# Expert layers: rows of the first two blocks gathered straight into their tiles, the gather of all rows behind the second block

## The diff under test

For the first two blocks of each expert layer the slots are not used. VectorE builds two small one-hot matrices `early_rows` (tokens x 128) from the number that each token has within its expert, TensorE multiplies `xn` by them straight into the rows of these blocks, and ScalarE (block 0) and VectorE (block 1) write them into `xe`. The products of block 1's rows stand around the transposition of block 0. The one-hot of all slots is written during block 0, and the gather of all 512 rows with its copies to `xs` stands behind the out product of block 1; block 2 and those after it take their tiles from `xs` as before. The key rows and the products for the state-space tables move behind block 0's out product. In the first layer the chunks have other places of the ring, and GpSimd clears `toep` and `xn` in the middle of its table work. One of the products that keep TensorE running before the gather (`run_on`, 5 with 512 columns) is gone in the first layer, and is 3 in the second.

```diff
-        place((0, n), (4, 5, 1, 2, 3, 0, 1, 2)[n] if n < 8 else (n - 8) % 3)
+        place((0, n), (1, 2, 0, 4, 5, 3, 1, 2, 0, 3)[n] if n < 10 else (1, 2, 0)[(n - 10) % 3])
...
@@ TensorE, experts(l)
-                run_on(6, 5, res[:, 0, 0:512])
+                if l == 1:
+                    run_on(6, 3, res[:, 0, 0:512])
+
+                pe.wait_ge(xn_ok, 4 * l + 4)
+                pe.wait_ge(perm_ok, PERM_ALL[0] * l + 1)
+                for k in range(KD):
+                    for t in range(NT):
+                        ins = mm(bank[k // 2][:, (k % 2) * P:(k % 2 + 1) * P], xn[:, t, k:D:KD], early_rows[:, 0, t, :],
+                                 start=(t == 0), stop=(t == NT - 1))
+                    if k % 2:
+                        ins.then_inc(xs_ps, 1)
...
-                for k in range(KD):
-                    if k >= 4:
-                        pe.wait_ge((xs_act, xs_dve)[k % 2], 4 * l + (k - 4) // 2 + 1)
-                    for t in range(NT):
-                        ins = mm(bank[k % 4][:, :], xn[:, t, k:D:KD], perm[:, t, :], start=(t == 0), stop=(t == NT - 1))
-                    ins.then_inc(xs_ps, 1)
-                pe.wait_ge(xs_act, 4 * (l + 1))
-                pe.wait_ge(xs_dve, 4 * (l + 1))
+                def second_rows(h):
+                    for k in range(4 * h, 4 * h + 4):
+                        for t in range(NT):
+                            ins = mm(bank[(1, 6)[h]][:, (k % 4) * P:(k % 4 + 1) * P], xn[:, t, k:D:KD], early_rows[:, 1, t, :],
+                                     start=(t == 0), stop=(t == NT - 1))
+                    ins.then_inc(xs_ps, 1)
+                def all_rows():
+                    pe.wait_ge(perm_ok, PERM_ALL[l])
+                    for k in range(KD):
...
+                        for t in range(NT):
+                            ins = mm(bank[k % 4][:, :], xn[:, t, k:D:KD], slot_rows[l][:, t, :], start=(t == 0), stop=(t == NT - 1))
+                        ins.then_inc(xs_ps, 1)
...
                     if b == 0:
-                        pe.wait_ge(routed, 2 * l + 2)
-                        key_rows().then_inc(key_ps, 1)
-                        if l == 0:
-                            pe.wait_ge(raw_in, 64)
-                            pe.wait_ge(fold_ok, 7)
-                            for m in range(2):
-                                read_weights(m)
+                        pe.wait_ge(perm_ok, PERM_ALL[0] * l + 2)
+                        second_rows(0)
                     pe.wait_ge(hg_ok, n + 1)
                     turn_hidden().then_inc(t_ps, 1)
+                    if b == 0:
+                        second_rows(1)
...
                     for h in range(2):
                         product(extra + [v_of(V_AT[l, e][0]) for e in ours], TILE, h).then_inc(y_ps, 1)
+                    if b == 0:
+                        ...
+                        key_rows().then_inc(key_ps, 1)
+                        ...
+                    if b == 1:
+                        all_rows()
@@ ScalarE, experts(l)
-                for k in range(0, KD, 2):
-                    act.wait_ge(xs_ps, KD * l + k + 1)
-                    a.activation(xs[:, k, 0:SLOTS], bank[k % 4][:, :], ACT.Copy, ...).then_inc(xs_act, 1)
+                for part in range(CHUNKS):
+                    act.wait_ge(xs_ps, XS_ALL * l + part + 1)
+                    for k in (2 * part, 2 * part + 1):
+                        ins = a.activation(xe[:, k, :], bank[part][:, (k % 2) * P:(k % 2 + 1) * P], ACT.Copy, ...)
+                    ins.then_inc(xe_ok, 1)
@@ VectorE, block loop
-                    if b + 1 < NBLK[l]:
+                    if b == 0:
+                        spread(l)
+                        second_rows()
+                        ...
+                    elif 1 < b < NBLK[l] - 1:
                         take(b + 1)
...
+                    if b == 1:
+                        all_rows()
+                        take(2)
```

More of the change, by code:

```diff
@@ L282, in trunk @@
         cnt3, ord3, own3, spare = [by_three(k) for k in range(4)]
-        pick3 = xT[:, 4, 0:108].rearrange("p (m q b) -> p m q b", m=3, q=3)
-        top3, own32 = xT[:, 5, 0:12], xT[:, 6:7, 0:NEXP]
+        pick3 = xT[:, 0, 64:172].rearrange("p (m q b) -> p m q b", m=3, q=3)
+        top3, own32 = xT[:, 1, 64:76], xT[:, 2:3, 64:64 + NEXP]
         pick_part = route_tmp[:, :]
@@ L350, in trunk @@
         TABLE_AT = {}
+        early_rows = yrow[:, 0:2 * NT * P].rearrange("p (b t c) -> p b t c", b=2, t=NT)
+        placed = prod2[:, :, :, :].rearrange("p t r e -> p t (r e)")
+        slot_rows = [slot_w(4)[:, 0:NT * SLOTS].rearrange("p (t s) -> p t s", t=NT),
+                     xT[:, 4:8, :].rearrange("p k t -> p (k t)").rearrange("p (t s) -> p t s", t=NT)]
+        XS_EARLY, XS_ALL = 6, 6 + KD
+        PERM_ALL = [4, 9]
         for n in range(NQ):
@@ L437, in trunk @@
         block = ctx.enter_context(nc.Block())
-        tiles_in = lambda l, b: len(BLOCKS[l][b]) + SPARE[l]
+        tiles_in = lambda l, b: (CHUNKS, 2)[b] if b < 2 else len(BLOCKS[l][b]) + SPARE[l]
         def xe_count(l, b):
@@ L505, in experts @@
                 if l == 0:
-                    for n in range(2, 4):
-                        sp.wait_ge(proj_ps, 2 * (4 + n))
+                    for n in range(2):
+                        sp.wait_ge(proj_ps, 2 * (6 + n))
                         load_chunk(0, n)
@@ L511, in experts @@
                         load_expert_v(0, e)
-                    for n in range(4, 6):
-                        sp.wait_ge(mix_ps, 2 * (n - 3))
+                    for n, needs in ((5, 2), (2, 4)):
+                        sp.wait_ge(mix_ps, needs)
                         load_chunk(0, n)
-                    for n in range(2):
+                    for n in (3, 4):
                         load_chunk(0, n)
@@ L716, in read_tables @@
             def read_tables():
[L719 to L722, removed]
+                pool.wait_ge(h_ps, hid_done(0, 1, 0))
                 pool.wait_ge(read0_ok, 2)
@@ L736, in read_tables @@
                             c.link(ins)
+                    if l == 1:
+                        pool.wait_ge(xs_ps, XS_ALL)
+                        c.mark(g.memset(toep, 0.0))
+                        g.memset(xn[:, :, :], 0.0).then_inc(zero_ok, 1)
                 ins.then_inc(read_ok, 1)
@@ L952, in experts @@
                 act.preload_act_table_set("silu_and_others")
-                for k in range(0, KD, 2):
-                    act.wait_ge(xs_ps, KD * l + k + 1)
-                    a.activation(xs[:, k, 0:SLOTS], bank[k % 4][:, :], ACT.Copy, scale=gains[:, 1 + 2 * l, k:k + 1]).then_inc(xs_act, 1)
+                for part in range(CHUNKS):
+                    act.wait_ge(xs_ps, XS_ALL * l + part + 1)
+                    for k in (2 * part, 2 * part + 1):
+                        ins = a.activation(xe[:, k, :], bank[part][:, (k % 2) * P:(k % 2 + 1) * P], ACT.Copy, scale=gains[:, 1 + 2 * l, k:k + 1])
+                    ins.then_inc(xe_ok, 1)
                 for b in range(NBLK[l]):
@@ L967, in experts @@
                         first_read_table()
+                    if b == 1:
+                        for k in range(0, KD, 2):
+                            act.wait_ge(xs_ps, XS_ALL * l + XS_EARLY + k + 1)
+                            a.activation(xs[:, k, 0:SLOTS], bank[k % 4][:, :], ACT.Copy, scale=gains[:, 1 + 2 * l, k:k + 1]).then_inc(xs_act, 1)
                 act.wait_ge(routed, 2 * l + 2)
@@ L1325, in route @@
                 dve.wait_ge(pos_ps, l + 1)
-                c.mark(v.tensor_copy(pos[:, :, :], bank[5][:, 0:2 * NEXP].rearrange("p (t e) -> p t e", t=NT)))
-                c.link(v.tensor_copy(cnt[:, :], bank[5][:, 2 * NEXP:3 * NEXP]))
-                c.link(v.tensor_tensor_scan(cum, ones[:, 0:NEXP], cnt[:, :], 0.0, ALU.mult, ALU.add))
-                c.link(tt(base[:, :], cum, cnt[:, :], ALU.subtract))
-                c.link(tt(slot_all[:, :, :], pos[:, :, :], base[:, :].unsqueeze(1).to_broadcast((P, NT, NEXP)), ALU.add))
@@ L1331, in chosen @@
-                def chosen(src, row):
-                    for t in range(NT):
[L1334 to L1352, removed]
+                pos_in = bank[5][:, 0:2 * NEXP].rearrange("p (t e) -> p t e", t=NT)
@@ new lines, in route, with early @@
+                c.link(stt(out=placed[:, :, 0:NEXP], in0=pos_in, scalar=1.0, in1=sel[:, :, :], op0=ALU.add, op1=ALU.mult))
+                dve.wait_ge(consts, 5 + l)
+                def early(b, first, lo, numbers):
+                    some = numbers.shape[-1]
+                    dst = early_rows[:, b, :, lo:lo + some * TILE].rearrange("p t (q c) -> p t q c", c=TILE)
+                    for t in range(NT):
+                        ins = tt(dst[:, t], iota_slot[:, first:first + TILE].unsqueeze(1).to_broadcast((P, some, TILE)),
+                                 bc(numbers[:, t, :], (P, some, TILE)), ALU.is_equal)
+                        if t < NT - 1:
```

(115 more changed lines are left out.)

## What the kernel has to compute

```python
grp = jnp.argmax(grp_logits, axis=-1)
...
top_v, top_i = lax.top_k(in_grp, MOE_TOPK)
...
for e in range(N_EXPERTS):
    a, v = jnp.split(xt @ w_e_in[e], 2, axis=-1)
    y = y + gate[:, e:e + 1] * ((jax.nn.silu(a) * v) @ w_e_out[e]).astype(f32)
```

## Where the time went without the edit

| | before |
|---|---|
| time, median of 3 runs | 899.29 us (898.62 to 899.47) |
| profiled execution: its time, its span | 902.52 us, 900.7 us |
| TensorE busy | 734.8 us (82% of the span) |
| mean over the span, all transfers | 260 GB/s |
| VectorE reads the counts of the experts, first and second expert layer | at 261.56 and 634.97 us |
| first hidden product of the two expert layers | at 286.60 and 657.83 us |
| SyncE issues the first expert-in chunk after the preloaded ones | at 294.65 and 661.15 us |

### Profiler output for the unedited kernel

The page is one execution under the profiler, slowest core; times in us unless marked ns, Lnnn a source line. Parts: engine busy times, 40 slices in busy tenths (PEclk is TensorE's granted clock), DMA queues, the critical chain, the costliest instruction groups (busy, mean ns, idle before and its releaser), DMA issues. The chain is left out here.

```text
span 900.7 us, 11211 instructions
## 1 busy us (share of the span) xinstructions
PE 734.8 (82%) x4407; PEld 383.3 (43%) x4407; DVE 304.0 (34%) x752; ACT 137.9 (15%) x277; POOL 171.8 (19%) x323
## 2 busy tenths in 40 slices
PE   3999979899987974788788657999969767777794
PEld 3888657765454311344343245446622211122121
DVE  2255165422172116243453289024541111111113
ACT  2112314313120100000000221102201000000001
POOL 5010024200071599200004446100000000000000
PEclk9999989999978988888898786998989988889898
DMA  7843220002890899999999950567059999999961
GB/s 239 292 145 137 93 94 1 1 1 94 328 278 0 339 409 410 409 408 380 411 407 403 396 183 3 224 257 267 1 225 409 409 410 409 408 409 409 409 261 48
DMA packets 82633, 234.51 MB, mean 260 GB/s; under 512 B 19216, under 2 KB 19344, under 8 KB 82448
## 3 DMA queue, kind: packets, MB, share of 16 engines
q1 hardware_dynamic: 82576, 233.73, 67.8%
HBM read 232.67 MB, written 1.05 MB: 259 GB/s over the span
## 5 line engine op out<-in xcount | busy, mean ns | idle before, releaser
L1986 PE MATMUL bank<-ring_w,xe 128*32 128x512 f32 (+1 forms) x1200 | 150.5, 628 | 21.0 <-DMA ring_w<-in_w_expert_in 11.4
L2027 PE MATMUL bank<-ring_v,act_gT 128*32 128x512 f32 (+1 forms) x600 | 99.3, 815 | 69.3 <-DMA ring_v<-in_w_expert_out 66.5
L1986 PEld LDWEIGHTS bank<-ring_w,xe 128*32 128x32 f32 x1200 | 35.7, 113 | 120.0 <-issue 93.4
L2027 PEld LDWEIGHTS bank<-ring_v,act_gT 128*32 128x32 f32 x600 | 24.0, 144 | 131.1 <-issue 130.4
L1630 DVE TENSOR_TENSOR act_g<-act_a,bank 128x256 f32<-128x256 f32 x19 | 8.0, 421 | 209.4 <-ACT act_a L960 209.3
L606 POOL TENSOR_TENSOR rstd<-msq,neghalf 128x2 f32<-128x2 f32 x5 | 3.5, 701 | 376.2 <-DVE msq L1033 376.2
L2035 PE MATMUL bank<-yrow,iota_slot 128*128 128x512 f32 x152 | 74.9, 617 | 0.2 <-issue 0.2
L1913 PE MATMUL bank<-xT,ring_w 128*128 128x256 f32 x320 | 73.5, 394 | 1.8 <-issue 1.5
L1913 PEld LDWEIGHTS bank<-xT,ring_w 128*128 128x128 f32 x320 | 63.2, 198 | 11.6 <-issue 1.9
L2183 PE MATMUL bank<-ring_w,xn 128*128 128x512 f32 x128 | 57.7, 609 | 0.0
L747 POOL TENSOR_TENSOR s5tmp<-rot_c,rot_f 128x128 f32<-128x128 f32 x64 | 27.0, 452 | 120.9 <-PE bank L2021 119.6
(11 more groups left out here) (413 smaller groups left out, 953.4 us busy)
## 6 DMA issues: line engine op xcount, KB each, us to landing
ring_w<-in_w_expert_in SPq DMA_DIRECT2D x32, 2048.0 KB, 18.3
ring_v<-in_w_expert_out SPq DMA_DIRECT2D x64, 1024.0 KB, 14.6
ring_w<-in_w_expert_in SPq DMA_DIRECT2D x40, 1536.0 KB, 20.3
ring_w<-in_w_in_even SPq DMA_DIRECT2D x7, 2048.0 KB, 9.1
ring_w<-in_w_glu SPq DMA_DIRECT2D x4, 2048.0 KB, 16.1
ring_w<-in_w_out_even SPq DMA_DIRECT2D x2, 2048.0 KB, 8.0
ring_w<-in_w_expert_in SPq DMA_DIRECT2D x4, 1024.0 KB, 18.9
res<-in_x SPq DMA_DIRECT2D x8, 128.0 KB, 2.9
```

Of the source, the lines that this page charges most:

```text
L1986: ins = mm(bank[0][q * rows:(q + 1) * rows, :], xe[:, k, q * rows:(q + 1) * rows], w(k), start=(k == 0), stop=(k == KD - 1))
L2027: ins = mm(bank[2 + h][q * rows:(q + 1) * rows, :], act_gT[:, k, q * rows:(q + 1) * rows], w(k, h), start=(k == 0), stop=(k == 1))
```

## Forecast, written ahead of the run

The prediction took the weight stream to bound both expert layers; gains of 8 us in the first and 6 to 7 us in the second gave 899.3 - 15 = 884 us, range 875 to 893.

## Measured

Run time stayed within half a per cent, down by 0.39%.

| | before | changed |
|---|---|---|
| median of 20 runs | 899.38 us (895.93 to 902.92) | 896.28 us (893.21 to 898.83) |
| ratio to the kernel before, 95% interval | | 0.9961 [0.9948, 0.9974] |
| profiled execution: its time, its span | 902.52 us, 900.7 us | 895.63 us, 893.9 us |
| TensorE busy | 734.8 us | 742.1 us |
| the gather ahead of block 0 begins, first layer | 267.47 | 263.34 |

The kernel is 3.5 us faster by the ratio (2.3 to 4.7 us by its interval), where 15 us were forecast. The two profiled executions are 6.8 us apart, because the one of the kernel before, with 902.52 us, is among its slowest; so the profiles serve for where the time goes, and the medians and ratios for how much it is. Block 0 does begin 15 us earlier in both layers, and block 2 begins 5 us later.

The account below looks back on a forecast made before the run.

Parts of the forecast that it names:

- The expert layers are bound by the weight stream, and what counts is when places come free: Both expert layers: weight stream moves 409 GB/s once blocks run, nearly idle before; only hidden products free ring places.
- 16 products of 128 columns take 4.1 us: Gathering one early block's rows: 16 products take about 4.1 us, since eight such products took 2.05 us.
- Block 0 begins near 268 and 644 us: First and second expert layer: block 0 begins near 268 instead of 286.6, and near 644 instead of 657.8 us.
- The rest of the way from block 0 to block 2: Each expert layer: 34.9 us plus 4.1, 14.1 and about 5, some 58 us; block 2 begins near 326 and 701.
- Block 2 frees its first place 2 us after it begins: Each expert layer: the idle weight stream goes on 2 us after block 2 begins, at 328 and 703 us.
- After the hole the stream goes on: Each expert layer: after idling about 16 and 9 us, the weight stream resumes at 328 and 703 us.
- The stage between the layers simply moves forward: Between the two expert layers: the stage should simply move forward; no separate size given.
- a way to a slower kernel: Work between blocks 0 and 2 stretches over 8 us per layer; time about 903 us; slower given 0.06.

## Review

### Why the prediction was wrong

The main cause of the measured outcome: the products that gather the rows of blocks 0 and 1 took twice the time they were costed at, mostly because the loads of their weights read every eighth element. The kernel went from 899.38 to 896.28 us (ratio 0.9961 [0.9948, 0.9974]); with the same rows stored packed, and nothing else changed, it took 0.982 [0.978, 0.986] of the kernel before (882.06 us). That is 13 us (9 to 17), and the gap to the forecast of 884 us is 12 us.

That the one cost comes so near to the whole gap is partly luck, for two more misses stood against each other. The slow start of block 2, which the forecast did not have, cost 7 us (3 to 10). And the way from block 0 to block 2 was, without the two costs, shorter than forecast: with the rows packed and the wait before block 2 filled by unused products, it took 54.5 and 51.3 us in the two layers instead of 58, and the kernel took 0.9751 of the kernel before (877.49 us), some 7 us less than forecast.

Point by point:

- *The expert layers are bound by the weight stream, and what counts is when places come free.* Right. With the gather of all rows left out in the second layer alone, the stream lost its hole (406 instead of 279 GB/s from 680 to 700 us), and that layer became 8 to 10 us shorter. The holes had the forecast length, too: from the last full rate (about 318 and 694 us) to the next load that SyncE issued (333.45 and 701.21 us) it was about 15 and 7 us, where 16 and 9 were forecast.
- *16 products of 128 columns take 4.1 us.* This step failed. The size was taken from the key rows, 8 products in 2.05 us, which have as many columns but weights without a stride. The gathers took 7.89 and 7.87 us for block 0 and 4.07 + 3.98 us for block 1, so each layer had some 3.8 + 4.0 us more before block 2, 15.5 us in all. Weight loads took 335 ns instead of 187 to 193, and one record of the gathers some 250 ns, whether it moved 128 columns or, in the kernel whose gather of all rows was cut down to 8 columns, 8 (16 records in 3.97 us). Packed, 16 records took 2.05 us, just what the key rows had, and block 0's gather in the second layer 3.81 us. In the first layer it took 5.72 us even so, at a granted clock of 0.64: of the 15.5 us the stride made about 14, and the clock there the rest. The Trainium skill, "Advanced Engine Details and Errata", section "SBUF Cachelines", says that an access in another 16-byte line each time pays a penalty. The trace agrees: with float32 elements 32 bytes apart every access is such a one, and the loads took 335 against 192 ns. Other strides were not run.
- *Block 0 begins near 268 and 644 us.* It began at 271.33 and 642.37 us. The terms, added to the arrival of the counts (261.56 + 1 + 4.1 and 634.97 + 4 + 4.1 us), give 266.7 and 643.1, so the forecast had about 1 us more than its terms. The first layer shows the slow gather. In the second, the gather was as slow, but the counts came 3.8 us earlier than in the kernel before. Of these, 2.1 us are the granted clock in products that no edit touched: the routing products took 4.42 us at 0.82, and 6.51 us at 0.54 in the profile of the kernel before. That is luck of this pair of profiles.
- *The rest of the way from block 0 to block 2.* 58 us were forecast; it was 58.7 and 55.5 us, with 8 us of gathering block 1's rows instead of 4 in it. The 34.9 us taken from the second layer of the kernel before had three things that the changed kernel did not have: block 0's hidden products took 8.40 us at a granted clock of 0.84 instead of 7.07 at 1.00, its out product 5.12 us at 0.70 instead of 3.64 at 1.00, and TensorE waited 2 us for the gate, which the gather of block 1's rows filled. That hid part of the error. For the first layer 2.1 us of products for the state-space tables were missing in the sum.
- *Block 2 frees its first place 2 us after it begins.* Too short. The 5.3 and 4.1 us for which TensorE waits for VectorE's copies were in the forecast, but not that block 2 then starts at a granted clock of 0.70 and 0.68 (part of it at 1.2 GHz, part at 2.4): SyncE issued the next load only 3.4 us after block 2 began in both layers. With the wait filled by four unused products the clock stayed at 1.00, SyncE came after 2.0 us in both layers, and the kernel ran at 0.9884 of the kernel before instead of 0.9961, 7 us (3 to 10). Block 2's first records explain 3 to 5 of them; whether there is more is within the noise.
- *After the hole the stream goes on.* Not quite at once. From 701.2 to 720 us it could have moved 7.7 MB at 409 GB/s, and the window of 344 GB/s says 6.9: the start took about 2 us of full rate. The kernel before pays it too, in its window 660 to 680 us (344 GB/s), but once a layer; the changed kernel has two starts. This is read from windows, no run isolates it.
- *The stage between the layers simply moves forward.* It did: 2.2 us at the end of the first layer's blocks (the loads for the gated unit issued at 495.11 instead of 497.30 us), 2.2 us at the first expert chunk of the second layer (569.10 instead of 571.29).

The forecast also named a way to a slower kernel: that the work between blocks 0 and 2 stretches by over 8 us in each layer, by VectorE's chain of keys or a lower clock. It did not: the 58.7 and 55.5 us are near the forecast of 58, and TensorE did not wait for the chain of keys. Half of the slow gathers, 3.8 us a layer, lies ahead of block 0, and on the way itself the lower clock showed only at block 2's start.

### What to carry to other kernels

When a large product is cut into small ones, cost them by their weight loads as well, and look at the stride of the stationary operand: a slow load was nearly free under 512 columns (14.07 against 13.95 us for 16 products) and set the pace under 128 (7.87 against 3.81 us). Take the size of a new instruction from a row that reads its operands the same way, not only one with the same shape. And where a change moves work from before a full buffer to behind its second use, work out when the buffer runs full again: from there on nearly each microsecond is paid (block 2 earlier by 14.6 us in two layers gave 13 us), the first slow microseconds of a TensorE that has waited among them.

### What the runs showed of the hardware

- The gathers' loads of 128 x 128 float32 weights took 187 to 193 ns packed at a granted clock of 1.00, and up to 334 ns where it was 0.50. With elements 32 bytes apart they took 312 to 340 ns, and the products over them did not follow the granted clock: the same 32 records took 7.89 us at 0.69, 7.87 us at 0.78, and 8.05 us (4.07 + 3.98) at 1.00. Packed ones took 5.72 us at 0.64 and 3.81 us at 1.00. So the stride cost less where the clock was low.
- The Trainium skill, "TensorE: Matmul & The Clock Gate", section "LDWEIGHTS (loading the stationary operand)", gives the columns divided by 1.2 in ns, an estimate of 107 ns for 128 columns. The gathers' float32 loads took 187 ns at best, and the stride adds to it; the measurement decides.
- After a wait of 4 to 5 us between two long runs of products the granted clock, 1.00 before, was between 0.56 and 0.70 over the next 5 to 6 us. Four products that nobody reads, in that wait, were worth 6 to 7 us of 896 (2 to 10).
